# A decoder layer on eight cores: x transfers wait for key steps, and squares and token sums move behind them

### What does this kernel compute?

```python
def rmsnorm(x, g):
    xf = x.astype(F32)
    y = xf * lax.rsqrt(jnp.mean(xf * xf, axis=-1, keepdims=True) + RMS_EPS)
    return (y * g.astype(F32)).astype(x.dtype)

h = rmsnorm(x, norm_mix[l])
z = h @ w_in
sb_qkv, sc_bcx, dsa_qkv, idx_q, idx_k, idx_w, gates = jnp.split(z, ...)
...
idx_logits = jnp.einsum('bqhd,bsd->bqhs', qii.astype(F32), kif) * (IDX_DIM ** -0.5)
score = jnp.einsum('bqh,bqhs->bqs', wi.astype(F32) * (IDX_HEADS ** -0.5), jax.nn.relu(idx_logits))
...
_, sel = lax.top_k(score, top_k)
```

### Which lines change?

`x` slices 4 to 7 wait for key steps before they are issued, as do the own x and the first two index query weights. Squares and their sums leave the loop over slices: slices 0 to 4 are squared behind the own tokens' square and added ahead of the own reciprocal, slices 5 to 7 behind the own root and behind `h`. TensorE does nine products of ones before the first key step; the own sum stands behind the last key step instead of ahead of it; the index weights' products go between those of the third index query, and the token sums and halo weights between those of the fourth. The first index query's eviction now stands ahead of the low half of the index key, and the token root and reciprocal stand behind the index queries; GpSimd's diagonal follows them.

```diff
+    WARM = 9
+    AHEAD = 4
+    EARLY_SQUARES = 5
...
             for k in range(1, KT):
+                if k >= AHEAD:
+
+                    sp.wait_ge(key_stepped, k - AHEAD + 1)
                 sp.dma_start(x_all[:, k], x_dram[k]).then_inc(x_in[k], 16)
+            sp.wait_ge(key_stepped, KT - AHEAD + 1)
             sp.dma_start(x[:], x_own_dram).then_inc(x_own_in, 16)
             for n in range(ITEM["IDXQ", 0], FIRST["GATE"] + RING):
+                if n - ITEM["IDXQ", 0] < 2:
+                    sp.wait_ge(key_stepped, KT - AHEAD + 2 + n - ITEM["IDXQ", 0])
...
             pe.wait_ge(const_set, 1)
+            w.wait_in(pe, ITEM["IDXK", 0])
+            for _ in range(WARM):
+                nc.tensor.matmul(psum[:, SUM, 0:P], sh["ones"][:], sh["ones"][:], start=True, stop=True)
             for k in range(KT):
-                if k == KT - 1:
-                    pe.wait_ge(own_added, 1)
-                    nc.tensor.matmul(psum[:, SUM, 0:T], sh["ones"][:], rstd_own[:], start=True, stop=True).then_inc(own_sum, 1)
...
+                    elif name == "SBK":
+                        last.then_inc(key_stepped, 1)
...
+            pe.wait_ge(own_added, 1)
+            nc.tensor.matmul(psum[:, WI, 0:T], sh["ones"][:], rstd_own[:], start=True, stop=True).then_inc(own_sum, 1)
...
+            own_item(("IDXQ", 0))
+            own_item(("IDXQ", 1))
+            pe.wait_ge(h_rep_done, 1)
+            own_item(("IDXQ", 2), index_weight)
             pe.wait_ge(all_added, KT - 1)
...
+            own_item(("IDXQ", 3), sums)
...
             for k in range(1, KT):
                 token_hi(k)
-                squares(k - 1)
             act.wait_ge(x_own_in, 16)
             nc.scalar.activation(sq_own[:], x[:], ACT.Square).then_inc(own_sq, 1)
-            squares(KT - 1)
+            for k in range(EARLY_SQUARES):
+                squares(k)
...
+            for k in range(EARLY_SQUARES, KT):
+                squares(k)
             act.wait_ge(w.w_used, ITEM["IDXK", 0] + 1)
...
             for k in range(2, KT):
                 token_lo(k)
-                add_squares(k - 1)
...
-            add_squares(KT - 1)
+            for k in range(1, EARLY_SQUARES):
+                add_squares(k)
             dve.wait_ge(own_root, 1)
             nc.vector.reciprocal(rstd_own[:], rstd_own[:]).then_inc(own_rstd, 1)
             dve.wait_ge(own_rstd, 1)
             for k in range(KT):
                 nc.vector.tensor_tensor(h[:, k], x_gain[:, k], rstd_own[:], ALU.mult).then_inc(own_h, 1)
+            for k in range(EARLY_SQUARES, KT):
+                add_squares(k)
...
+            index_query(0)
             for half in range(2):
                 keys = slice(half * BANK, (half + 1) * BANK)
```

More of the change, by code:

```diff
@@ L218, in build_projections @@
     mem_sq_in, mem_sqd, mem_added, mem_summed, mem_root = sem("mem_sq_in"), sem("mem_sqd"), sem("mem_added"), sem("mem_summed"), sem("mem_root")
+    key_stepped = sem("key_stepped")
     ON_DVE = 2
+    WARM = 9
+    AHEAD = 4
+    EARLY_SQUARES = 5
     def gain(k):
@@ L253, in _, with own_item @@
         def _(pe):
-            def own_item(item):
+            def own_item(item, beside=None):
                 n, o = ITEM[item], OWN_ORDER.index(item)
@@ L267, in own_item @@
                     last = nc.tensor.matmul(psum[:, o % 2, 0:T], w.tile(n, k), (x_gain if o < BT else h)[:, k], start=k == 0, stop=k == KT - 1)
+                    if beside:
+                        beside(k)
                 last.then_inc(w.w_used, 1)
@@ L327, in _, with token_sum, index_weight, index_weight_halo @@
                         last.then_inc(w.w_used, 1)
-            pe.wait_ge(all_added, KT - 1)
[L330 to L344, removed]
+                    elif name == "SBK":
+                        last.then_inc(key_stepped, 1)
+            pe.wait_ge(own_added, 1)
+            nc.tensor.matmul(psum[:, WI, 0:T], sh["ones"][:], rstd_own[:], start=True, stop=True).then_inc(own_sum, 1)
+            idx_w = small[:, SMALL["idx_w"]].rearrange("p (k c) -> p k c", k=KT)
+            def token_sum(t):
+                done = nc.tensor.matmul(psum[:, SUM, 2 * t:2 * t + 2], sq_sum[:, t * P:(t + 1) * P], sh["ones"][:, 0:2], start=True, stop=True)
+                if t == KB - 1:
+                    done.then_inc(tok_sum, 1)
+            def index_weight(k):
+                nc.tensor.matmul(psum[:, WI, 0:HEADS], h[:, k, HALO:T], idx_w[:, k], start=k == 0, stop=k == KT - 1)
+            def index_weight_halo(k):
+                done = nc.tensor.matmul(psum[0:HROWS, WI, HEADS:2 * HEADS], h_rep[:, k], idx_w[:, k], start=k == 0, stop=k == KT - 1)
+                if k == KT - 1:
+                    done.then_inc(wi_sum, 1)
+            def sums(k):
+                index_weight_halo(k)
+                token_sum(k)
+            own_item(("IDXQ", 0))
+            own_item(("IDXQ", 1))
+            pe.wait_ge(h_rep_done, 1)
+            own_item(("IDXQ", 2), index_weight)
+            pe.wait_ge(all_added, KT - 1)
+            own_item(("IDXQ", 3), sums)
             IQ, IK = (idx_q_hi, idx_q_lo), (idx_k_hi, idx_k_lo)
@@ L467, in _ @@
             act.wait_ge(own_sum, 1)
-            nc.scalar.activation(rstd_own[:], psum[:, SUM, 0:T], ACT.Sqrt, bias=sh["eps"][:], scale=1.0 / D).then_inc(own_root, 1)
+            nc.scalar.activation(rstd_own[:], psum[:, WI, 0:T], ACT.Sqrt, bias=sh["eps"][:], scale=1.0 / D).then_inc(own_root, 1)
+            for k in range(EARLY_SQUARES, KT):
+                squares(k)
             act.wait_ge(w.w_used, ITEM["IDXK", 0] + 1)
@@ L471, in _ @@
                 nc.scalar.activation(idx_k_hi[:, half * BANK:(half + 1) * BANK], psum[:, pair_bank(E_IDXK) + half], ACT.Copy).then_inc(idx_k_hi_done, 1)
-            act.wait_ge(tok_sum, 1)
-            nc.scalar.activation(rstd_tok[:], psum[:, SUM, 0:2 * KB].rearrange("p (t c) -> p t c", c=2)[:, :, 0], ACT.Sqrt, bias=sh["eps"][:],
-                                 scale=1.0 / D).then_inc(tok_root, 1)
             act.wait_ge(w.w_used, ITEM["SBK", 0] + 1)
@@ L483, in _ @@
                     nc.scalar.activation(idx_q_hi[rows, i, s], idx_q[rows, i], ACT.Copy).then_inc(idx_hi_done, 1)
+            act.wait_ge(tok_sum, 1)
+            nc.scalar.activation(rstd_tok[:], psum[:, SUM, 0:2 * KB].rearrange("p (t c) -> p t c", c=2)[:, :, 0], ACT.Sqrt, bias=sh["eps"][:],
+                                 scale=1.0 / D).then_inc(tok_root, 1)
             for head in range(HEADS):
@@ L599, in _ @@
                                   h[:, :, A0:HALO].unsqueeze(2).to_broadcast([P, KT, HEADS, LOOK])).then_inc(h_rep_done, 1)
-            pool.wait_ge(tok_rstd, 1)
-            nc.gpsimd.tensor_tensor(diagonal[:], sh["ident"][:].unsqueeze(1).to_broadcast([P, KB, P]),
-                                    rstd_tok[:].unsqueeze(2).to_broadcast([P, KB, P]), ALU.mult).then_inc(diagonal_done, 1)
             pool.wait_ge(idx_lo_done, 2 * BT)
@@ L608, in _ @@
                                       src[:, :, :, 0:LOOK].rearrange("p a s t -> p (a s) t")).then_inc(halo_gathered, 1)
+            pool.wait_ge(tok_rstd, 1)
+            nc.gpsimd.tensor_tensor(diagonal[:], sh["ident"][:].unsqueeze(1).to_broadcast([P, KB, P]),
+                                    rstd_tok[:].unsqueeze(2).to_broadcast([P, KB, P]), ALU.mult).then_inc(diagonal_done, 1)
             convolve(0)
@@ L662, in _, with index_query @@
                 nc.vector.tensor_tensor(h[:, k], x_gain[:, k], rstd_own[:], ALU.mult).then_inc(own_h, 1)
+            for k in range(EARLY_SQUARES, KT):
+                add_squares(k)
+            def index_query(i):
+                dve.wait_ge(w.w_used, ITEM["IDXQ", i] + 1)
+                nc.vector.scalar_tensor_tensor(idx_q[:, i], psum[:, i % 2, A0:T], HD ** -0.5, rstd_own[:, A0:T], ALU.mult, ALU.mult).then_inc(idx_out, 1)
+            index_query(0)
             for half in range(2):
@@ L667, in _ @@
                                         ALU.subtract).then_inc(idx_k_lo_done, 1)
-            dve.wait_ge(tok_root, 1)
-            nc.vector.reciprocal(rstd_tok[:], rstd_tok[:]).then_inc(tok_rstd, 1)
-            def index_query(i):
-                dve.wait_ge(w.w_used, ITEM["IDXQ", i] + 1)
-                nc.vector.scalar_tensor_tensor(idx_q[:, i], psum[:, i % 2, A0:T], HD ** -0.5, rstd_own[:, A0:T], ALU.mult, ALU.mult).then_inc(idx_out, 1)
-            index_query(0)
             index_query(1)
@@ L684, in _ @@
                     nc.vector.tensor_tensor(idx_q_lo[rows, i, s], idx_q[rows, i], idx_q_hi[rows, i, s].bitcast(F32), ALU.subtract).then_inc(idx_lo_done, 1)
+            dve.wait_ge(tok_root, 1)
+            nc.vector.reciprocal(rstd_tok[:], rstd_tok[:]).then_inc(tok_rstd, 1)
             for kb in range(KB):
```

### Where does the old version spend its time?

One profiled execution on the slowest core, in us unless ns is written; L12 is line 12 of the kernel. 1 busy time (PEld: TensorE's weight loads), 2 busy tenths in 40 slices (PEclk: granted clock), 3 DMA queues, 4 the chain that ended last, 5 costly groups with the idle time before them and its releaser, 6 DMA issues. The chain is left out here.

```text
span 641.3 us, 11215 instructions; the slowest of 8 cores (630.5 to 641.3 us)
## 1 busy us (share of the span) xinstructions
PE 608.0 (95%) x4634; PEld 551.2 (86%) x4634; DVE 410.7 (64%) x661; ACT 228.6 (36%) x392; POOL 164.7 (26%) x131
## 2 busy tenths in 40 slices
PE   3999999999999999989998999999799999999996
PEld 2798878999988899988887688999787889999984
DVE  3963799999999999137766655142202146787493
ACT  5734522222111301137766545220322322331371
POOL 2012525613132530000000644300214001662170
PEclk9998999999999999989999999999999999999999
DMA  8754633303321201284334122389693469999930
GB/s 251 268 171 141 215 99 99 100 1 132 111 86 66 66 1 66 79 282 133 129 102 132 67 99 99 129 249 326 226 315 135 136 197 321 339 337 319 338 150 34
DMA packets 28707, 105.00 MB, mean 164 GB/s; under 512 B 3184, under 2 KB 3312, under 8 KB 28400
## 3 DMA queue, kind: packets, MB, share of 16 engines
q1 hardware_dynamic: 28656, 104.28, 49.4%
HBM read 103.75 MB, written 0.52 MB: 163 GB/s over the span
## 5 line engine op out<-in xcount | busy, mean ns | idle before, releaser
L1320 PE MATMUL psum<-h,w_ring 128*128 128x130 f32 (+1 forms) x704 | 80.9, 276 | 2.1 <-DMA w_ring<-weights_in 2.0
L1320 PEld LDWEIGHTS psum<-h,w_ring 128*128 128x128 f32 x704 | 79.5, 192 | 3.2 <-issue 2.9
L272 PE MATMUL psum<-w_ring_low,p_h_hi 128*128 128x256 f32 x256 | 72.0, 281 | 0.0
L272 PE MATMUL psum<-p_w_hi,p_h_hi 128*128 128x256 f32 x256 | 71.8, 280 | 0.0
L272 PE MATMUL psum<-p_w_hi,p_h_lo 128*128 128x256 f32 x256 | 71.5, 279 | 0.0
L272 PE MATMUL psum<-p_h_hi,p_w_hi 128*128 128x512 f32 x144 | 57.8, 401 | 10.8 <-DVE p_h_lo L636 10.8
L549 POOL TENSOR_TENSOR w_ring_low<-w_ring,p_w_hi 128x1024 fp32r<-128x1024 f32 x15 | 35.9, 2403 | 86.3 <-ACT p_w_hi L410 86.3
L272 PE MATMUL psum<-p_h_hi,w_ring_low 128*128 128x512 f32 x144 | 57.6, 400 | 0.0
L272 PE MATMUL psum<-p_h_lo,p_w_hi 128*128 128x512 f32 x144 | 57.5, 399 | 0.0
L747 PE MATMUL psum<-h,w_ring 128*128 128x130 f32 x384 | 48.1, 282 | 2.7 <-DMA w_ring<-weights_in 2.0
L747 PEld LDWEIGHTS psum<-h,w_ring 128*128 128x128 f32 x384 | 46.2, 197 | 3.8 <-issue 2.9
(11 more groups left out here) (298 smaller groups left out, 1291.3 us busy)
## 6 DMA issues: line engine op xcount, KB each, us to landing
w_ring<-weights_in SPq DMA_DIRECT2D x161, 512.0 KB, 5.8
down_items<-down_in SPq DMA_DIRECT2D x22, 512.0 KB, 8.7
p_x_all<-x_all_in SPq DMA_DIRECT2D x8, 512.0 KB, 11.8
p_mem_sq<-mem_in SPq DMA_DIRECT2D x1, 1024.0 KB, 8.2
mem<-mem_in SPq DMA_DIRECT2D x1, 1024.0 KB, 12.3
x<-x_own_in SPq DMA_DIRECT2D x1, 528.0 KB, 16.1
f_gain_row<-gain_row_in SPq DMA_DIRECT2D x1, 512.0 KB, 6.4
out<-f_y SPq DMA_DIRECT2D x2, 256.0 KB, 2.0
```

What stands on the lines that cost most here:

```text
L272: last = nc.tensor.matmul(out, lhs(a), rhs(b), start=(start and (a, b) == (0, 0)), stop=(stop and a == 1))
L1320: last = nc.tensor.matmul(psum[:, ff_bank(n), 0:width], w.tile(FIRST["FF"] + n, k), sh["h"][:, k, lo:T], start=k == 0, stop=k == KT - 1)
```

### How long did it take before?

| what | value |
|---|---|
| profiled execution, its time | 643.05 us |
| span of the slowest core (6) | 641.3 us |
| spans of the others | 630.5 to 639.4 us |
| mean granted clock of the cores | 0.990 (core 6) to 0.999 |
| TensorE busy | 608.0 us, 95% |
| VectorE, ScalarE, GpSimd busy | 410.7, 228.6, 164.7 us |
| first product on core 6 | at 10.79 us |
| distance of products, 10.79 to 13.92 us | 0.43 us |
| distance of products afterwards | 0.23 us |
| h_lo of slice 1 on core 6 | from 13.21 us, 1.29 us |
| granted clock of core 6, 48 to 50 and 50 to 52 us | 0.54, 0.61 |

### Did it help?

New time over old: 1.0264, so slower.

The changed kernel takes 659.41 us in the median of 11 runs (656.64 to 661.20). The ratio to the kernel before is 1.0264, 95% interval 1.0241 to 1.0287: slower by 2.6%, some 17 us. The forecast was 648 us, 641 to 655 us. The kernel before took 640.69 to 644.78 us.

What follows compares the result with a forecast made beforehand. TensorE was taken to set the end of the first 50 us: first scores near 50.4 us against 47.2 us, plus 3.2 us, with 0.8 us for a lower clock plus 4 us on about 644 us: 648 us, range 641 to 655 us.

Steps and rivals of the forecast that it cites:

- The direction: Whole kernel: slower, net plus 4 us on about 644 us; chance of slower by over 2% 0.05, within 2% 0.93.
- the chain: From the own x, there near 30 us, VectorE needs 14.5 us up to the first index query, near 44.5 us.
- a wait of 0.88 us removed: TensorE before the first index scores: its only waiting, 0.88 us for the sum of the own squares, goes away.
- a slow start: First eight TensorE products stand 0.43 us apart, later ones 0.23 us; warming by products of ones is worth about 1.4 us.
- The pause: TensorE ends the second index query near 38.5 us; the third waits for the first query's eviction, about 6 us idle.
- The start: Key steps on TensorE should end near 34 us instead of 36 us: 2 us gained.
- a part for the second slice's low half: Key steps: that half is ready only at 14.5 us, while a warm TensorE wants it at 13.6 us.
- the last two queries "with the small products": Third and fourth index queries on TensorE: 5.9 us, so scores start near 50.4 us against 47.2 us.
- 0.8 us for a lower clock after the pause: TensorE after its idle time ahead of the third index query: 0.8 us, an estimate, added to net plus 3.2 us.
- The named way to the other side: Fewer queued transfers land early, idle time under 2 us, spread small products spare half clock at 48 to 52 us: 641 us.

### Why was the prediction wrong?

The forecast was 648 us with 641 to 655 us and a chance of 0.05 for slower by over 2%; the kernel takes 659.41 us, and is slower by 2.6%. The direction and the chain were right. The price of what follows the chain was not.

**Main cause.** The squares of the 1024 tokens were moved behind the key steps. Their seven sums, 1.28 us apart and 9.1 us on VectorE, stand between the own tokens' reduction and the eviction of the first index query. TensorE waits for that eviction 6.3 to 7.6 us ahead of the third index query, its granted clock falls to 0.50 in the wait, and stays there. With the squares back in the loop over slices and all else of the change left in, the kernel took 649.66 us, ratio 1.0060 instead of 1.0264: 2.04 of 2.64 points, some 13 us, and the pause was gone.

**The pause: right, slightly small.** Forecast: own x there near 30 us, 14.5 us of VectorE work, third query from 44.5 us, 6 us idle. Measured on core 6: own x there at 30.6 us, 15.4 us of work, start at 46.18 us, 7.36 us idle. The forecast's own terms for VectorE (1.6, 1.9, four times 1.2, 1, 1.7, 3.5 and 0.3 us) add up to 14.8 us and not to 14.5 us.

**The start: right in size, by other terms.** Forecast was that the key steps end near 34 us, 2 us early, from a wait of 0.88 us removed and a slow start worth 1.4 us, less a part for the second slice's low half, 0.9 us late. On core 6 the own sum's product behind the key steps stands at 34.31 us, since that slice was in time: the first product came 0.4 us later than before, and nothing was lost behind it. Three cores missed it. On two the second slice of x came late, although it does not wait for a key step; TensorE paused 1.8 and 2.1 us ahead of its key step, the clock fell to 0.50, and the own sum stood at 38.7 and 37.5 us. On one the first products were still 0.43 us apart, and the own sum stood at 35.6 us. In the kernel with the squares, the transfer waits and the small products put back as they had been, which has the same products of ones, four of eight cores began with that distance, so the quick start isn't certain.

**The step that failed: the last two queries "with the small products" in 5.9 us, plus 0.8 us for a lower clock after the pause.** They took 17.56 us on core 6. By rows:

- The sum left out the token sums, which had stood ahead of the first query: 1.7 us. In a row, the work of this stretch is 5.9 us plus 1.7 us, 7.6 us.
- Spreading is dearer than a row. With the squares and the transfer waits put back, at full clock, the steps of the fourth query stood 0.785 us apart (six in 4.71 us), and those of the third 0.45 us: 8 x 0.785 + 8 x 0.45 = 9.9 us. That is 2.3 us more.
- At half clock these 9.9 us became 17.56 us: 7.7 us more. The forecast took 0.8 us and named no row for it. That was too little even for a return as quick as the end of the slow start at the kernel's beginning, 3.1 us of products of 512 columns, which the forecast itself had priced at 1.4 us.

1.7 + 2.3 + 7.7 = 11.7 us, nearly all of the 13.3 us by which the first scores came later than the forecast's 50.4 us. The later chain gives the other 1.7 us (third query from 46.18 us instead of 44.5 us).

**Why the clock stayed low.** In the changed kernel it stood at 0.50 from about 42 to 69 us on core 6, while TensorE showed no wait after 46.18 us. With the small products taken out from between the full ones and put behind them, and a pause of 6.2 to 7.8 us still there, the clock was back 3 to 6 us after the restart, the stretch took 11.9 us, and the kernel 656.92 us, ratio 1.0174. With the pause cut to 3.79 us but the small products spread, the clock stayed at 0.50 until some 63 to 68 us, and the kernel took 659.18 us, ratio 1.0217. So the pause lowers the clock, and the spread stream doesn't raise it. The pause is the larger part: kept without the spread it cost 1.74 points, the spread kept without the pause 0.60 points, both together 2.64.

The Trainium skill, "TensorE: Matmul & The Clock Gate", section "HAM oscillation — how this bites in real kernels", describes a kernel in which the wait for a transfer between two groups of products is long enough to put TensorE to half rate, so that the next group starts cold. The trace agrees for a wait for VectorE: 0.74 over 40 to 44 us and then 0.50, in a pause that ends at 46.18 us on core 6.

**The named way to the other side failed.** It said that the small products spread between full ones would spare the half-clock stretch near 48 to 52 us that two cores showed before. It took the pause to be under 2 us; it was 6.3 to 7.6 us. And the sparing doesn't hold either: with no pause at all (squares and transfer waits put back, small products spread), the clock fell on eight of eight cores (ratio 1.0057). With the small products put back in rows where they had been, it fell on three, and the first scores came at 45.87 to 46.60 us, against 46.55 to 48.10 us in the kernel before.

**What the transfer waits do.** They don't make the pause: without them and with the squares late it is still 3.79 us, and with the squares back and the waits kept it is gone. They do lengthen it, from 3.79 us to 6.3 to 7.6 us, since the own x comes later. By themselves they cost 2.8 us in a comparison in which nothing else differed and squares and small products were back in place (646.94 against 644.13 us): there the clock fell to 0.50 on six of eight cores between 38 and 44 us, around a wait of 0.64 us ahead of the token sums, which the two others had too. With the small products spread they cost nothing that could be measured (ratio 1.0060 with them, 1.0057 without).

**What stays open.** Whether the products of ones with the moved own sum alone are a gain over the kernel before: the two runs of 643.50 and 644.75 us had a single one of it beside them, 649.69 us, to compare with. That the small share of columns in the spread stream is what the clock responds to is argued from these stretches, not isolated. Which part of the transfer waits costs the 2.8 us is open too.

### What carries over to other kernels?

Work moved behind a busy stretch isn't free because its engine idles elsewhere: here the sums had run between the slices, where TensorE waited for none of them. Once they were moved, VectorE idled about 2 us ahead of each late slice, and 9 us of sums stood in the one chain that TensorE waits for. Price what runs after a pause at half clock, and take the time of its return from rows of the same kind of products, not from large ones. Small products between full ones were dearer than in a row at full clock, and kept half clock going where full products had ended it.

### What did the runs show of the hardware that was not expected?

A stream of products of 132 columns and products of 2 to 8 columns by turns, without a wait in the records, left the granted clock at 0.50 for 17 us on core 6, and took it from 1.00 to 0.50 on all eight cores where no pause stood ahead (squares and transfer waits put back). At full clock a step with one large and two small products took 0.785 us, where the same products in rows come to 0.23 + 0.06 + 0.21 = 0.50 us (7.45 us for 32 large ones, 0.49 us for 8 with the halo, 1.70 us for 8 token sums).

Waiting made the transfers themselves look faster, not the data earlier: the own x took 4.8 us from issue to landing on core 6 against 16.1 us before, when all eight slices had been issued in the 6 us ahead of it. But it was issued at 25.75 us instead of 7.31 us, and so landed at 30.6 us instead of 23.4 us.
